# Second block: linear queries, keys and values by seven products of smaller size each

## The diff under test

The tokens, the depth and the output columns of each linear projection are split in two halves. Instead of the eight products of quarter size (128 tokens x 512 deep x 256 columns) that make a projection, seven are computed from sums and differences of quarters. The four token sums (`tsum`) are made once for all three projections. The four weight sums are made on VectorE for each, one of them in place in the ring slot, and for the keys into `yT` and `ysT`. A product of four depth tiles accumulates into one of three regions. `main` takes four products one upon the other, and ScalarE copies it out after each; `second` and `fifth` are added on VectorE to what was copied (`add_second`, `add_fifth`, `add_third`). The region `fifth` then takes a second product (`seven_third`), for which TensorE waits until `add_fifth` has read it. TensorE interleaves the three projections; for the values, one product stands between the first transposes and the keys' and one after those.

```diff
-MID_USES = [("m_qa", 2), ("m_kva", 2), ("m_qb", 2), ("m_kb", 2), ("m_vb", 2), ("m_wo0", 4), ("m_wo1", 4)]
+MID_USES = [("m_qa", 2), ("m_kva", 2), ("m_qb", 5), ("m_kb", 5), ("m_vb", 5), ("m_wo0", 4), ("m_wo1", 4)]
...
+        SEVENS = ("m_qb", "m_kb", "m_vb")
+        def mid_regions(i):
+            b = MU.buf[SEVENS[i]]
+            return acc[b][:, 0:256], acc[b][:, 512:768], (aux2, pmod)[i % 2][:, 0:256]
+        def mid_quarters(i):
+            w = shaped(ring[:, MID_RING["mid", SEVENS[i]][0], :], KT, 512)
+            return w[:, 0:4, 0:256], w[:, 0:4, 256:512], w[:, 4:8, 0:256], w[:, 4:8, 256:512]
+        def mid_sums(i):
+            odd = yT.rearrange("p k n -> p (k n)"), ysT.rearrange("p k n -> p (k n)")
+            return ((shaped(odd[0][:, 0:1024], 4, 256), shaped(odd[0][:, 1024:2048], 4, 256), shaped(odd[1][:, 1024:2048], 4, 256))
+                    if i == 1 else (s1, s2, s4))
...
-            mid_token_chunk("m_qb", 512)
-            mid_token_chunk("m_kb", 512)
+            def seven_product(dst, x, w, signal, opens=False):
+                for k in range(4):
+                    mm = pe.matmul(dst, x[:, k, :], w[:, k, :], start=(opens and k == 0), stop=(k == 3), skip_group_check=True)
+                mm.then_inc(signal, 1)
+            def seven_first(i):
+                name = SEVENS[i]
+                mid_arrived(name)
+                w11, _, w21, _ = mid_quarters(i)
+                b = MU.buf[name]
+                main, second, _ = mid_regions(i)
+                pe.wait_ge(acc_free[b], MU.turn[name])
+                seven_product(main, hT[:, 0:4, 0:P], w11, acc_full[b], True)
+                seven_product(second, hT[:, 4:8, 0:P], w21, up_second, True)
+            def seven_middle(i):
+                n, b = 11 * DEPTH + i, MU.buf[SEVENS[i]]
+                main, _, fifth = mid_regions(i)
+                w1, w2, _ = mid_sums(i)
+                _, w12, _, _ = mid_quarters(i)
+                pe.wait_ge(s_ready, 51 * DEPTH + 3 * i + 2)
+                pe.wait_ge(t_ready, 10 * DEPTH + 2)
+                pe.wait_ge(first_out, n + 1)
+                seven_product(main, tsum[:, 1], w2, acc_full[b])
+                seven_product(fifth, tsum[:, 0], w1, up_fifth, True)
+                pe.wait_ge(s_ready, 51 * DEPTH + 3 * i + 3)
+                pe.wait_ge(t_ready, 10 * DEPTH + 3)
+                pe.wait_ge(main_out, 3 * n + 1)
+                seven_product(main, tsum[:, 2], w12, acc_full[b])
+            def seven_fourth(i):
+                n, b = 11 * DEPTH + i, MU.buf[SEVENS[i]]
+                pe.wait_ge(s4_ready, 17 * DEPTH + i + 1)
+                pe.wait_ge(main_out, 3 * n + 2)
+                seven_product(mid_regions(i)[0], hT[:, 4:8, P:2 * P], mid_sums(i)[2], acc_full[b])
+            def seven_third(i):
+                n, b = 11 * DEPTH + i, MU.buf[SEVENS[i]]
+                pe.wait_ge(t_ready, 10 * DEPTH + 4)
+                pe.wait_ge(fifth_out, n + 1)
+                seven_product(mid_regions(i)[2], tsum[:, 3], mid_quarters(i)[3], acc_full[b])
+            seven_first(0)
+            seven_middle(0)
+            seven_first(1)
+            seven_fourth(0)
+            seven_third(0)
+            seven_middle(1)
+            seven_first(2)
+            seven_fourth(1)
+            seven_third(1)
+            seven_middle(2)
             pe.wait_ge(mid_n, 1)
             transposes([(qa2[:, t, P * j:P * j + P], aux[:, SEQ * j + P * t:SEQ * j + P * t + P])
                         for j in range(4) for t in range(T)], t2)
-            def keys_transposes():
-                pe.wait_ge(t2_out, 1)
-                transposes([(kd2[:, t, g].rearrange("p a d -> p (a d)"), aux[:, SEQ * g + P * t:SEQ * g + P * t + P])
-                            for g in range(2) for t in range(T)], t2)
-            mid_token_chunk("m_vb", 512, keys_transposes)
+            seven_fourth(2)
+            pe.wait_ge(t2_out, 1)
+            transposes([(kd2[:, t, g].rearrange("p a d -> p (a d)"), aux[:, SEQ * g + P * t:SEQ * g + P * t + P])
+                        for g in range(2) for t in range(T)], t2)
+            seven_third(2)
...
-            for name, dst in (("m_qb", qb2), ("m_kb", kb2)):
-                for t in range(T):
-                    last = act.activation(dst[:, t, :], mid_full(name, t)[:, 512 * t:512 * t + 512], ACT.Copy,
-                                          scale=D2 ** -0.5 if name == "m_qb" else 1.0)
-                last.then_inc(acc_free[MU.buf[name]], 1)
+            def seven_copy(i, count, dst, signal):
+                b = MU.buf[SEVENS[i]]
+                act.wait_ge(acc_full[b], MU.full[SEVENS[i]] + count)
+                act.activation(dst, mid_regions(i)[0], ACT.Copy, scale=1.0 if i else D2 ** -0.5).then_inc(signal, 1)
+            def first_copy(i):
+                seven_copy(i, 1, (qb2, kb2, vb2)[i][:, 0, 0:256], first_out)
+            def middle_copies(i):
+                seven_copy(i, 2, (qb2, kb2, vb2)[i][:, 0, 256:512], main_out)
+                seven_copy(i, 3, (qb2, kb2, vb2)[i][:, 1, 256:512], main_out)
+            def last_copy(i):
+                seven_copy(i, 4, (qb2, kb2, vb2)[i][:, 1, 0:256], main_out)
+            first_copy(0)
+            middle_copies(0)
+            first_copy(1)
+            last_copy(0)
+            middle_copies(1)
+            first_copy(2)
+            last_copy(1)
+            middle_copies(2)
             act.activation(rps[:, 0:1], epsc[:, 0:1], ACT.Exp)
             act.wait_ge(t2, 1)
             copy(qTa2.rearrange("p h n -> p (h n)"), aux).then_inc(t2_out, 1)
-            copy(vb2[:, 0, :], mid_full("m_vb", 0)[:, 0:512])
+            last_copy(2)
             act.wait_ge(t2, 2)
             copy(kTa2.rearrange("p h n -> p (h n)"), aux[:, 0:512]).then_inc(t2_out, 1)
-            copy(vb2[:, 1, :], mid_full("m_vb", 1)[:, 512:1024]).then_inc(acc_free[MU.buf["m_vb"]], 1)
...
+            def seven_sums(i):
+                w11, w12, _, w22 = mid_quarters(i)
+                w1, w2, _ = mid_sums(i)
+                slot, value = MID_RING["mid", SEVENS[i]]
+                dve.wait_ge(landed[slot], value)
+                tt(w1, w12, w11, ALU.subtract).then_inc(s_ready, 1)
+                D_()
+                tt(w2, w22, w1, ALU.subtract).then_inc(s_ready, 1)
+                tt(w12, w22, w12, ALU.subtract).then_inc(s_ready, 1)
+            def seven_fourth_sum(i):
+                D_()
+                tt(mid_sums(i)[2], mid_quarters(i)[2], mid_sums(i)[1], ALU.subtract).then_inc(s4_ready, 1)
+            def seven_add(i, dst, region):
+                return stt(dst, mid_regions(i)[region], 1.0 if i else D2 ** -0.5, dst, ALU.mult, ALU.add)
+            def add_second(i):
+                dve.wait_ge(first_out, 11 * DEPTH + i + 1)
+                dve.wait_ge(up_second, 11 * DEPTH + i + 1)
+                seven_add(i, (qb2, kb2, vb2)[i][:, 0, 0:256], 1)
+            def add_fifth(i):
+                dve.wait_ge(main_out, 3 * (11 * DEPTH + i) + 2)
+                dve.wait_ge(up_fifth, 11 * DEPTH + i + 1)
+                seven_add(i, (qb2, kb2, vb2)[i][:, 1, 256:512], 2).then_inc(fifth_out, 1)
+            def add_third(i):
+                b = MU.buf[SEVENS[i]]
+                dve.wait_ge(main_out, 3 * (11 * DEPTH + i) + 3)
+                dve.wait_ge(acc_full[b], MU.full[SEVENS[i]] + 5)
+                seven_add(i, (qb2, kb2, vb2)[i][:, 0, 256:512], 2)
+                D_().then_inc(acc_free[b], 1)
+            x11, x21, x12, x22 = (hT[:, 4 * k:4 * k + 4, P * t:P * t + P] for k in range(2) for t in range(T))
+            D_()
+            tt(tsum[:, 0], x21, x22, ALU.add).then_inc(t_ready, 1)
+            D_()
+            tt(tsum[:, 1], tsum[:, 0], x11, ALU.subtract).then_inc(t_ready, 1)
+            tt(tsum[:, 2], x11, x21, ALU.subtract).then_inc(t_ready, 1)
+            D_()
+            tt(tsum[:, 3], x12, tsum[:, 1], ALU.subtract).then_inc(t_ready, 1)
+            seven_sums(0)
+            seven_fourth_sum(0)
             dve.wait_ge(late_in, 16 * 8)
             ts(qn2, qn2, D2 ** -0.5, None, ALU.mult)
             tt(rwt, rwt, bc(cols2[:, W_N2:W_GM], 2, 36), ALU.mult).then_inc(x_rd, 1)
@@ -2586,6 +2726,8 @@
                 dve.wait_ge(acc_free[MU.buf[name]], MU.turn[name] + 1)
             dve.tensor_reduce(ss[:, 0:16], sqa2.rearrange("p t (h d) -> p (t h) d", d=D2), AX, ALU.add)
             dve.tensor_reduce(ss[:, 16:20], sqk2.rearrange("p t (h d) -> p (t h) d", d=D2), AX, ALU.add).then_inc(a2_ss, 1)
+            seven_sums(1)
+            seven_fourth_sum(1)
             dve.wait_ge(mid_rt, 1)
             dve.reciprocal(rs[:, 0:20], rs[:, 0:20])
             D_()
@@ -2609,11 +2751,21 @@
                 for t in range(T):
                     dve.tensor_copy(kd2[:, t, :, i, :], shaped(ka2[:, t, :], 2, D2))
             D_().then_inc(mid_n, 1)
-            for name in ("m_qb", "m_kb"):
-                dve.wait_ge(acc_free[MU.buf[name]], MU.turn[name] + 1)
+            add_second(0)
```

(17 more changed lines are left out.)

## What the kernel has to compute

```python
IN_SPLITS = (A_WIDTH, A_WIDTH + A_KV_WIDTH, A_WIDTH + 2 * A_KV_WIDTH,
             A_WIDTH + 2 * A_KV_WIDTH + B_WIDTH, A_WIDTH + 2 * A_KV_WIDTH + 2 * B_WIDTH)
...
        u = _rms_norm(h, norm1_g[l])
        proj = u @ w_in[l]                        # (256, 1024) @ (1024, 2304)
        qa, ka, va, qb, kb, vb = jnp.split(proj, IN_SPLITS, axis=-1)
        oa = _rms_norm(_global_axial_gqa(qa, ka, va, q_norm_g[l], k_norm_g[l]), out_norm_a_g[l])
        ob = _rms_norm(_longnet_mixture(qb, kb, vb), out_norm_b_g[l])
        h = h + jnp.concatenate([oa, ob], axis=-1) @ w_out[l]
...
    q = _apply_rotary(q, ang)                     # in _longnet_mixture, q = qb
    k = _apply_rotary(k, ang)
```

## Where the time went without the edit

| | before |
|---|---|
| median of 3 runs | 1850.94 us (1850.13 to 1853.84) |
| the profiled execution's own time | 1853.49 us |
| its span in the profile | 1851.7 us |
| mean granted clock of TensorE | 0.993 of full speed |
| TensorE busy with matmuls | 1794.5 us, 97% |
| VectorE busy | 882.0 us, 48% |
| ScalarE busy | 441.3 us, 24% |
| chain that ended last | TensorE 86%, VectorE 6%, DMA 3%, ScalarE 2% |
| of it in line 1219, `mid_token_chunk` | 3% |

### One profiled run, no edit

The page is one execution under the profiler, slowest core; times in us unless marked ns, Lnnn a source line. Parts: engine busy times, 40 slices in busy tenths (PEclk is TensorE's granted clock), DMA queues, the critical chain, the costliest instruction groups (busy, mean ns, idle before and its releaser), DMA issues.

```text
span 1851.7 us, 24497 instructions
## 1 busy us (share of the span) xinstructions
PE 1794.5 (97%) x10340; PEld 1293.2 (70%) x10340; DVE 882.0 (48%) x1548; ACT 441.3 (24%) x995; POOL 0.8 (0%) x9
## 2 busy tenths in 40 slices
PE   6999999999999999999999999999999999999997
PEld 2477687899999658688889999946854443444432
DVE  4452267467889644237646778635241121111212
ACT  4254121223330254312213332015220100001002
POOL 0000000000000000000000000000000000000000
PEclk8999999999999999999999999999999999999999
DMA  9753364374646574337246446373359999999993
GB/s 388 287 195 124 134 217 148 112 252 138 225 173 257 182 250 171 108 136 273 91 149 215 155 143 219 98 271 137 137 220 428 427 427 428 426 428 428 427 427 132
DMA packets 137596, 443.53 MB, mean 240 GB/s; under 512 B 8848, under 2 KB 58384, under 8 KB 123664
## 3 DMA queue, kind: packets, MB, share of 16 engines
q1 hardware_dynamic: 135200, 438.77, 62.4%
q10 hardware_dynamic: 2288, 3.21, 0.5%
HBM read 440.12 MB, written 1.84 MB: 239 GB/s over the span
## 4 chain that ended last, share of the span: by engine, by line
PE 86%; DVE 6%; DMA 3%; ACT 2%; DVEq 1%; issue 1%; SPq 0%; PEldq 0%; ACTq 0%; PEld 0%
PE acc L787 19%; PE acc L1372 12%; PE acc L1094 10%; PE acc L797 7%; PE aux L1411 6%; PE acc L1355 4%; PE acc L1155 3%; PE acc L1219 3%; PE aux L1155 3%; PE aux L1094 2%; PE aux L711 2%; PE acc L1420 2%; PE pmod L1094 2%; PE aux L1420 2%; DMA ring<-in_ada_first 1%; PE pmod L1155 1%
## 5 line engine op out<-in xcount | busy, mean ns | idle before, releaser
L787 PE MATMUL acc<-hT,ring 128*128 128x256 f32 x1280 | 284.8, 382 | 0.0
L787 PEld LDWEIGHTS acc<-hT,ring 128*128 128x128 f32 x1280 | 242.4, 191 | 39.7 <-issue 7.4
L1372 PE MATMUL acc<-ring,yT 128*64 128x512 f32 x512 | 169.2, 594 | 0.0
L797 PE MATMUL acc<-ring,hT 128*128 128x512 f32 (+1 forms) x352 | 152.1, 590 | 1.0 <-ACT hT L1586 0.8
L2823 DVE TENSOR_TENSOR xT<-xT,acc 128x1024 f32<-128x1024 f32 x17 | 20.8, 1221 | 233.8 <-PE acc L1420 233.8
L797 PEld LDWEIGHTS acc<-ring,hT 128*128 128x128 f32 x352 | 67.2, 193 | 78.6 <-issue 74.0
L1372 PE MATMUL acc<-area,yT 128*64 128x512 f32 x384 | 112.9, 594 | 0.0
L2000 DVE SCALAR_TENSOR_TENSOR ring<-ring,cspread 128x1024 f32<-128x1024 f32 x80 | 93.6, 1221 | 27.3 <-DMA ring<-in_ada_rest 27.3
L1372 PEld LDWEIGHTS acc<-ring,yT 128*64 128x64 f32 x512 | 52.4, 137 | 74.4 <-issue 74.4
L1496 ACT ACTIVATE area<-aux 128x512 f32<-128x512 f32 (+3 forms) x65 | 41.7, 676 | 236.3 <-PE aux L711 230.7
L1094 PE MATMUL acc<-zb,ring 128*128 128x128 f32 x704 | 86.2, 276 | 4.5 <-ACT gates L1496 4.5
(11 more groups left out here) (495 smaller groups left out, 2803.6 us busy)
## 6 DMA issues: line engine op xcount, KB each, us to landing
ring<-in_w_in SPq DMA_DIRECT2D x34, 2048.0 KB, 9.4
ring<-in_ffn_w_up SPq DMA_DIRECT2D x44, 1024.0 KB, 7.7
ring<-in_ada_rest SPq DMA_DIRECT2D x20, 2048.0 KB, 8.2
ring<-in_w_up SPq DMA_DIRECT2D x17, 2048.0 KB, 19.0
ring<-in_w_down SPq DMA_DIRECT2D x17, 2048.0 KB, 18.6
ring<-in_w_gate SPq DMA_DIRECT2D x16, 2048.0 KB, 15.7
area<-in_w_up SPq DMA_DIRECT2D x12, 2048.0 KB, 19.2
area<-in_w_down SPq DMA_DIRECT2D x12, 2048.0 KB, 17.9
```

Of the source, the lines that this page charges most:

```text
L787: mm = pe.matmul(acc[LU.buf[use]][:, SEQ * j:SEQ * j + SEQ], w[:, k, c0:c0 + P], x[:, k, :], start=(k == 0), stop=(k == n - 1))
L797: mm = pe.matmul(acc[LU.buf[use]][:, at:at + width], x[:, k, P * t:P * t + P], w[:, k, :], start=(k == 0), stop=(k == n - 1))
L1372: mm = pe.matmul(dst[CAP * e:CAP * e + CAP, :], xg[:, b, k, CAP * e:CAP * e + CAP], w[:, k, :], start=(k == 0), stop=(k == KT - 1))
```

## Measured

Change in run time: +0.21%.

| | before | after |
|---|---|---|
| median, 20 runs each | 1850.56 us (1848.07 to 1853.86) | 1853.78 us (1851.50 to 1857.74) |
| ratio to before | | 1.0021, 95% interval 1.0015 to 1.0028 |
| span of the profiled execution | 1851.7 us | 1850.4 us |
| TensorE busy | 1794.5 us | 1787.4 us |
| VectorE busy | 882.0 us | 902.4 us |

The kernel became 0.21% slower, about 3.9 us by the ratio. TensorE is busy 7 us less and the time is longer all the same; these 7 us are not all saving, as single executions also differ in how long TensorE ran at a lowered clock. The two spans say the opposite of the medians: single executions of one kernel differ by up to 6 us.

A forecast was written before the change was run, and what follows sets the result against it. TensorE was taken to set the pace: 4.6 us saved, spent in a stall of about 5 us behind VectorE, plus 1 to 3 us of lowered clock, summed to +1.5 to +2 us. Forecast 1852.7 us, 8 in 10 between 1849.6 and 1855.8.

The forecast's parts named there:

- within 0.2%: Whole kernel's time stays within 0.2% of the kernel before; chance 0.77.
- slower: Whole kernel becomes slower by over 0.2%; chance 0.18.
- The saving: TensorE's three linear projections: 96 wide instructions at 41.9 us become 168 narrow ones at 37.3 us, saving 4.6 us.
- The wait: Queries' last product: TensorE arrives at 1238.7, VectorE's adds release the fifth region at 1243.7; a stall of about 5 us.
- The clock: After the 5 us stall, TensorE's lowered granted clock costs some 1 to 3 us more.
- After it I find no further stall: Projections behind the queries' wait: copies are hidden by the second product behind the transposes; queries' rotation and adds keep ahead.
- The sum: Net change of the kernel's time from saving, stall and lowered clock: +1.5 to +2 us.
- The way to 1856 us: Lowered clock lasts longer and a second VectorE wait opens in keys' or values' products; slower by over 0.2%, chance 0.18.
- The way to over 0.2% faster: VectorE's chain would need to end some 4 us earlier than its rows say; chance 0.05.
- What follows only shifts with it: Everything in the kernel after the changed stretch merely moves in time with it.

The follow-up runs named there:

- changed again: The changed kernel run once more, unaltered, as yardstick beside the other experiments on the same chip: 1852.42 us, ratio 1.0016 to the kernel before.

## Afterwards

### Why the prediction was right

The prediction said that the narrower products save about 4.6 us on TensorE, that VectorE's added sums make it wait about as long, and that a lowered clock after the wait makes the kernel a little slower. The mechanism held; the sizes behind the wait were put too low. Forecast were 1852.7 us in a range of 1849.6 to 1855.8; measured were 1853.78. Of the three cases "within 0.2%" had 0.77 and "slower" 0.18; the ratio, 0.21% with an interval of 0.15 to 0.28%, lies on the line between the two.

Below, "the first scores" are the start of the attention scores behind the three projections, counted from a mark: the axial queries' matmuls just ahead of the change.

- **The main cause.** VectorE makes the keys' four weight sums (4.9 us) inside the chain that normalizes and rotates the axial queries and keys. Only behind that chain does it make the add that frees the PSUM region for the linear queries' last product. TensorE waited there for 5.3 us, and its lowered clock then cost another 1.6 to 2.3 us. Together that is more than the 4.4 us that the narrower products save. With the two adds up to that one placed ahead of that rotation, and the queries' third add ahead of the values' weight sums, the wait was gone and the kernel took 1847.21 us, 0.9987 of the kernel before, where the changed kernel took 1852.42 us on the same chip. With the keys' sums put into an idle stretch of VectorE instead, the wait was 0.82 us and the time 1848.20 us.
- **The saving.** 168 narrow instructions for 96 wide ones were priced to save 4.6 us. Without the wait, the first scores came 4.42 us earlier than before the change, all extras counted. By the distance of starts, 21 products of 1.73 us are 36.3 us where the wide ones took 41.2 (96 times 0.429), which is 4.9 us. The saving is real; it was hidden.
- **The wait.** Forecast: about 5 us, from VectorE's chain ending at 1242.9, the adds at 1243.7 and TensorE ready at 1238.7. Measured, with the 4.87 us added by which the mark stands earlier in that profile: 1242.4, 1243.4 and 1238.1. The gap was 5.41 us, from where the product could have started to where it did.
- **The clock.** Forecast: 1 to 3 us. Measured: 1.64 and 2.25 us in two profiles of the same kernel; with the wait filled by matmuls whose result nobody reads the granted clock stayed at 1.00 and the slow product took 1.80 us instead of 3.37.
- **What was off.** "After it I find no further stall" missed a wait of 0.30 us ahead of the keys' transposes, for ScalarE's copy of the first. The sum was given as +1.5 to +2 us, though its own terms (4.6 saved, 5 waited, 1 to 3 for the clock) reach from +1.4 to +3.4; the trace has +2.64 us at the first scores. The likeliest case should have been the middle of that, near 1853.3. Apart from the clock, the first scores were to start within 1 us of before; they started 1.00 us later (2.64 less 1.64).
- **The other ways it might have gone.** The way to 1856 us needed a second wait on VectorE in the keys' or values' products; the profiles show none. The way to over 0.2% faster was said to need VectorE's chain to end some 4 us earlier. With the keys' sums moved out of it the add came 4.4 us earlier, and the kernel was 0.13% faster than before (0.03 to 0.22%): that condition alone was not shown to be enough.
- **"What follows only shifts with it"** was true for the 43.9 us from the first scores to the output projection, to within 0.02 us, and to within 0.05 for the last 490 us, from the first expert on. It wasn't true between. The stretch from the output projection to the routing, the stage that picks each token's experts, took 43.24 us before and 43.46 after, why stays open. The routing, from its first small matmul to the first expert's, took 7.35 us before and 8.01 after, 8.30 in the second profile of the changed kernel, 5.73 with the adds ahead. Those differences go both ways and come with where the clock is low, as the last section shows. From the mark to the end, the first profile of the changed kernel is 3.57 us longer than the one before: 2.64 up to the first scores and 0.9 in these two stretches, which the forecast put at nothing.
- **What stays open.** With the adds ahead the medians moved by 2.3 us (by the ratio's interval 0.6 to 4.3), where the first scores moved by 4.42. In the one execution profiled, mark to end was 4.23 us shorter than before: the routing was 1.6 us shorter, and one row of matmuls near the end, at half clock in this profile alone, 1.6 us longer. What took the rest in the other executions was not shown.

The Trainium skill, on its page "TensorE: Matmul & The Clock Gate", in "Part 1: The HAM clock gate", lists two states of TensorE's clock, 1.2 GHz when idle and 2.4 GHz when busy, and says of a kernel's start that the same kernel shows different numbers of slow matmuls from run to run. Behind this wait in mid-kernel the two profiles of the changed kernel differ in the same way: one slow product in the first, one and a part of the next in the second, 1.64 and 2.25 us.

### What to carry to other kernels

Before giving an idle engine new work, look at what on that engine's own queue stands behind the new work, and which of it the bottleneck waits for. VectorE was busy 48% of the time, and 4.9 us of sums still made up 4.4 of the 5.3 us for which TensorE stopped, because two adds of 0.4 us stood behind them. Place the small instruction that releases a buffer right where its operands are ready, ahead of long chains, and put preparatory sums where the engine waits for something else. Price a long wait of TensorE at its length and the slow instructions after it: behind the wait of 5.3 us they cost 1.6 to 2.3 us more, behind the one of 0.8 us only 0.07.

### What the runs showed of the hardware that was not expected

The lowered clock moves about from one execution to the next. TensorE's timeline in the six profiles, cut into stretches (us; one execution each):

| | before | changed | changed again | adds ahead | sums in gap | wait filled |
|---|---|---|---|---|---|---|
| start to mark | 1207.09 | 1202.22 | 1205.73 | 1206.12 | 1204.04 | 1204.90 |
| mark to first scores | 59.82 | 62.46 | 63.08 | 55.40 | 56.46 | 60.89 |
| to output projection | 43.88 | 43.88 | 43.89 | 43.88 | 43.88 | 43.91 |
| to routing | 43.24 | 43.46 | 43.47 | 43.47 | 43.47 | 44.01 |
| routing | 7.35 | 8.01 | 8.30 | 5.73 | 7.35 | 5.72 |
| experts to end | 490.32 | 490.37 | 490.33 | 491.90 | 490.30 | 490.37 |

The largest spread, 4.9 us, lies ahead of the mark, where all six kernels have the same instructions. Some 3 us of it fall between 36 and 172 us after the start, where the profile before falls behind the first one of the changed kernel. From 30 to 40 us its granted clock was 0.67 and from 40 to 50 us 0.89, and both were 1.00 in the other. That is why the two spans said the opposite of the medians.

The second spread is at the routing, where TensorE waits 0.2 to 3.0 us for VectorE. The timelines of the changed kernel and of the one with the adds ahead:

```profile
1352.02 0.64 PE L1417 MATMUL pmod<-ysT,kc 128*128 128x32 f32 x2 [3.00 <-DVEq L2884]
...
1354.42 5.46 PE L1427 MATMUL acc<-hT,zb 128*128 128x128 f32 x32
...
1360.03 0.64 PE L1444 MATMUL acc<-gates,yT 128*64 128x512 f32 x1
```

```profile
1342.60 4.96 PE L736 MATMUL aux<-kc,ones 128*128 128x256 f32 x14
1348.87 0.41 PE L1417 MATMUL pmod<-ysT,kc 128*128 128x32 f32 x2 [1.32 <-DVEq L2884]
...
1350.64 3.81 PE L1427 MATMUL acc<-hT,zb 128*128 128x128 f32 x32 [0.46 <-DVE hT L2892]
...
1354.60 0.64 PE L1444 MATMUL acc<-gates,yT 128*64 128x512 f32 x1
```

And their windows of 1.5 us there, the changed kernel first:

```profile
1352.00:1353.50 1.50, 1.48 (x7) 1.48 (x8) 0.33 (x2) 1.17 (x2) 0.00 (x0) 0.50 0.00 0
```

```profile
1344.37:1345.87 1.50, 1.50 (x5) 1.23 (x4) 1.20 (x9) 1.13 (x2) 0.00 (x0) 0.50 0.90 371
...
1348.87:1350.37 1.50, 1.30 (x10) 1.19 (x10) 0.85 (x4) 1.14 (x2) 0.00 (x0) 1.00 0.00 0
```

In the one the clock was at 0.50 (1.2 GHz) while the routing's matmuls ran, and they took 5.46 us; in the other it was low earlier, under filling matmuls ahead of VectorE's result, and the same matmuls took 3.81 us. There the low clock cost nothing: the 14 filling instructions took 4.96 us instead of 3.27, and TensorE's wait behind them was 1.32 us instead of 3.00. The profile with the adds ahead lost its gain of 1.6 us again at the end, where 16 instructions of an expert's product took 3.49 us at half clock and 1.92 or 1.93 in the five others. Why the clock is low at one place in one execution and at another in the next stays open.

Single executions point the same way. Of the 31 runs of the kernel before that were made beside the experiments, the seven with the highest mean granted clock, 0.997, took 1848.5 us on average, the six with 0.993 or 0.994 took 1853.1. With the adds ahead, the three runs at 0.997 took 1844.9 us on average, 3.7 us less than before at the same clock, which is nearer to the 4.42 us of the mark. Such a choice of runs is made afterwards, so it is a hint and no proof.
